# Modulation products of a two-block kernel: conditions stationary on four column groups instead of weights stationary

### What does this kernel compute?

```python
# block 1, with the condition c for the sequence and c_ctx for the context
mod_lat = silu(c) @ w_ada + b_ada            # 1024 -> 3 * 1024
mod_ctx = silu(c_ctx) @ w_ada + b_ada
sh_l, sc_l, g_l = split(mod_lat, 3)
p = (rmsnorm(h, norm_w) * (1 + sc) + sh) @ w_in    # for sequence and context
h = rmsnorm(h + g_l * mixer_output(p, ssd_bidir(p, ...)), final_norm_w)
# block 2, with its own condition c_2
shift, scale, gate = split(silu(c_2) @ w_ada_2 + b_ada_2, 3)
proj = (layer_norm(x) * (1 + scale) + shift) @ w_in_2
out = layer_norm(ALPHA * x + gate * (mix(proj) @ w_out_2)) * gain + bias
```

### Which lines change?

The three conditions are padded with zeros to 32 columns and become the stationary operand everywhere. A piece of weight is now 1 MB: four 128-deep slices of 512 columns. Each of its four products goes to its own group of 32 columns of the array (its own 32 PSUM partitions), and two pieces accumulate into one bank. ScalarE copies the bank to SBUF, and a further product with a constant matrix `add3` sums the four partial rows and turns them into columns. The early half is 8 pieces with 4 turns (of 4 products each); in the late half two pieces stand at chunks 0 and 1 of each of the eight blocks, and one turn stands behind every chunk from (UU, 2) to (ZP, 1). The order of the pieces on ScalarE and VectorE is adapted. The gates are turned to rows by one more transpose, and their store moves from block ZP to block ZP+2.

```diff
@@ SyncE
-                    sp.dma_start(wb[j % 3], a["wada"][j // 2 + KT * (j % 2)]).then_inc(a_in[j % 3], 16)
+                def load_ada(i):
+                    if i >= 2:
+                        sp.wait_ge(S["mod_used"], i - 1)
+                    sp.dma_start(early_w[i % 2], a["wada"][2 * EARLY_GROUPS[i // 2] + i % 2]).then_inc(a_in[i % 2], 16)
...
                 load_ada(0)
+                load_x(0)
                 load_ada(1)
-                load_x(0)
-                load_ada(2)
                 load_x(1)
-                for j in range(3, 16):
-                    load_ada(j)
-                    load_x(j - 1)
-                    if j in (10, 13):
-                        load_w(0 if j == 10 else 1)
-                for t in range(15, TT):
+                for i in range(2, 8):
+                    load_ada(i)
+                    load_x(i)
+                    if i == 5:
+                        load_w(0)
+                for t in range(8, TT):
                     load_x(t)
+                    if t == 12:
+                        load_w(1)
...
                     if b == ZP:
-                        sp.wait_ge(S["grow"], 1)
-                        sp.dma_start(a["gate_rows"][0:1, :], grow[0:1, CH:3 * CH]).then_inc(S["g_out"], 16)
-                        sp.dma_start(a["gate_rows"][1:2, 0:CH], grow[2:3, 3 * CH:4 * CH]).then_inc(S["g_out"], 16)
-                        sp.dma_start(a["gate_rows"][1:2, CH:2 * CH], grow[2:3, 0:CH]).then_inc(S["g_out"], 16)
-                        sp.wait_ge(S["g_out"], 48)
+                        sp.wait_ge(S["half_used"], 16)
...
+                    if b == ZP + 2:
+                        sp.wait_ge(S["grow"], 1)
+                        sp.dma_start(a["gate_rows"].rearrange("m (k p) -> (m k) p", p=P), late_rows[0:2 * KT, :]).then_inc(S["g_out"], 16)
@@ ScalarE
+                def early_rows_out(n):
+                    act.wait_ge(S["mod_used"], 2 * n + 2)
+                    act.activation(early_rows[n], PS[:, n, :], ACT.Copy).then_inc(S["mod_rows"], 1)
+                def load_late(i):
+                    if i >= 2:
+                        act.wait_ge(S["half_used"], i - 1)
                     else:
                         act.wait_ge(S["chunk"], chunks_before(UU))
+                    act.dma_start(late_w[i % 2], a["wada"][8 + i]).then_inc(l_in[i % 2], 16)
+                def late_rows_out(m):
+                    act.wait_ge(S["half_used"], 2 * (m // 4) + 2)
+                    if m >= 1:
+                        act.wait_ge(S["late_turned"], m)
+                    act.activation(late_rows[:], PS[:, 4 + m // 4 % 2, m % 4 * P:(m % 4 + 1) * P], ACT.Copy).then_inc(S["late_rows"], 1)
...
                     for c in range(nch(b)):
                         evacuate(b, c)
-                        if (b, c) in half_at and half_at[b, c] + 3 < 32:
-                            load_half(half_at[b, c] + 3)
+                        if (b, c) in late_at and late_at[b, c] + 2 < 16:
+                            load_late(late_at[b, c] + 2)
+                        if next_slot(b, c) in turn_at:
+                            late_rows_out(turn_at[next_slot(b, c)])
+                        if (b, c) == (ZP + 1, 1):
+                            act.wait_ge(S["gate_turned"], 1)
+                            act.activation(late_rows[0:2 * KT, :], PS[0:2 * KT, 7, 0:P], ACT.Copy).then_inc(S["grow"], 1)
@@ TensorE
-                        mm = pe.matmul(out[:, j, 0:3], weights[j % 3][:, q, :], sc3[:, q, :], start=(q == 0), stop=(q == KT - 1))
+                def mod_piece(sem, weights, i, bank):
+                    pe.wait_ge(sem[i % 2], 16 * (i // 2 + 1))
+                    for j in range(4):
+                        mm = pe.matmul(PS[32 * j:32 * (j + 1), bank, :], sc3[:, 4 * (i % 2) + j, :], weights[i % 2][:, j, :],
+                                       start=(i % 2 == 0), stop=(i % 2 == 1), skip_group_check=True)
                     return mm
+                def turn_early(n):
+                    pe.wait_ge(S["mod_rows"], n + 1)
+                    for q in range(4):
+                        mm = pe.matmul(PS[:, n, 4 * q:4 * q + 3], early_rows[n][:, q * P:(q + 1) * P], add3[:],
+                                       start=True, stop=True, skip_group_check=True)
+                    mm.then_inc(S["mod_turned"], 1)
...
+                def turn_late(m):
+                    if m == 0:
+                        pe.wait_ge(S["group_read"], groups_before(UU))
+                    pe.wait_ge(S["late_rows"], m + 1)
+                    pe.matmul(PS[:, 6 + m // 16, 4 * (m % 16):4 * (m % 16) + 3], late_rows[:], add3[:], start=True, stop=True,
+                              skip_group_check=True).then_inc(S["late_turned"], 1)
...
-                for j in range(16):
-                    if j % 2 == 0 and j >= 8:
-                        pe.wait_ge(S["mod"], j // 2 - 3)
-                    mod_first(j)
-                    if j >= 3:
-                        turn_x(j - 3)
+                for i in range(8):
+                    mod_piece(a_in, early_w, i, i // 2).then_inc(S["mod_used"], 1)
+                    if i in (3, 5, 7):
+                        turn_early((i - 3) // 2)
+                    turn_x(i)
+                turn_x(8)
+                turn_early(3)
+                turn_x(9)
...
+                        if (b, c) in late_at:
+                            late_piece(late_at[b, c])
+                        if (b, c) in turn_at:
+                            turn_late(turn_at[b, c])
@@ where the slots lie
-    half_at = {(UU + j // 4, j % 4): j for j in range(32)}
+    late_at = {(UU + i // 2, i % 2): i for i in range(16)}
+    turn_at = {(UU + m // 4 + (2 + m % 4) // 4, (2 + m % 4) % 4): m for m in range(32)}
+    next_slot = lambda b, c: (b, c + 1) if c < 3 else (b + 1, 0)
```

More of the change, by code:

```diff
@@ L131, in front @@
         work = sb("p1_work", [P, 3 * BW + TOK])
-        c3, sc3 = sb("c3", [P, KT, 3]), sb("silu_c3", [P, KT, 3])
+        c3, sc3 = sb("c3", [P, KT, 3]), sb("silu_c3", [P, KT, 32])
+        add3, late_rows, gate_cols = sb("mod_sum", [P, 3]), sb("mod_rows", [P, P]), sb("gate_cols", [P, 2 * KT])
         stat = sb("hm_stat", [P, 3, 2])
@@ L147, in front @@
         xTc = spare[:, KT * CTX:2 * KT * CTX].rearrange("p (k n) -> p k n", n=CTX)
[L148 to L151, removed]
+        PIECES_AT = {6: ((0, 0), (0, 1)), 7: ((0, 2), (0, 3)), 9: ((1, 0), (1, 1)), 10: ((1, 2), (1, 3), (0, 4)),
+                     11: ((0, 5), (0, 6), (0, 7)), 12: ((1, 4), (1, 5)), 13: ((1, 6), (1, 7), (2, 0)),
+                     14: ((2, 1), (2, 2), (2, 3)), 15: ((2, 4), (2, 5)), 16: ((2, 6), (2, 7)),
+                     17: tuple((3, q) for q in range(4)), 18: tuple((3, q) for q in range(4, KT)), 19: tuple((4, q) for q in range(KT))}
         PIECES = [p for n in sorted(PIECES_AT) for p in PIECES_AT[n]]
[L153 to L156, removed]
+        mod_bank = lambda n: PS[:, n, 0:16].rearrange("p (k c) -> p c k", c=4)[:, 0:2, :]
+        early_w = [t.rearrange("p (j m) -> p j m", m=CH) for t in (work[:, 6 * D:8 * D], spare[:, 0:2 * D])]
+        late_w = [spare[:, n * 2 * D:(n + 1) * 2 * D].rearrange("p (j m) -> p j m", m=CH) for n in range(2)]
+        early_rows = [spare[:, 2 * D + n * CH:2 * D + (n + 1) * CH] for n in range(4)]
+        EARLY_GROUPS = (0, 2, 1, 3)
         tiles = lambda t: t.rearrange("p (k n) -> p k n", n=P)
@@ L166, in front @@
         st_b = [acc[:, 2 * FD + n * CH:2 * FD + (n + 1) * CH] for n in range(2)]
-        psC2 = PS[:, 4, 0:64].rearrange("p (m c) -> p m c", c=4)
+        late_bank = lambda n, c: PS[:, 6 + n // 2, 32 * (n % 2):32 * (n % 2) + 32].rearrange("p (m c) -> p m c", c=4)[:, :, c]
         def turned_to(t, half):
@@ L176, in front @@
         k = kit
-        S = k.sems("p1_", ("c_in", "silu_c", "mod_used", "mod", "square", "root", "xn", "turned_x", "out_a", "out_v",
+        S = k.sems("p1_", ("c_in", "c_pad", "silu_c", "mod_used", "mod_rows", "mod_turned", "mod", "square", "root", "xn", "turned_x", "out_a", "out_v",
                            "hi", "lo", "w_hi", "w_lo", "chunk", "read", "conv", "act", "pool", "pads", "turned", "group_read",
-                           "tok_out", "act_out", "raw_out", "d_out", "inv_in", "half_used", "grow", "g_out", "b_in",
+                           "tok_out", "act_out", "raw_out", "d_out", "inv_in", "half_used", "late_rows", "late_turned", "gate_cols", "gate_turned", "grow", "g_out",
                            "mod2", "dt_sum", "dt_in", "ask", "exp", "adt", "acum", "acum_read", "wst_ready", "r_turned", "r_hi", "r_lo",
@@ L182, in front @@
         w_in = [k.sem(f"p1_w_loaded{n}") for n in range(2)]
-        a_in = [k.sem(f"p1_ada_loaded{n}") for n in range(3)]
-        l_in = [k.sem(f"p1_late_ada_loaded{n}") for n in range(3)]
+        a_in = [k.sem(f"p1_ada_loaded{n}") for n in range(2)]
+        l_in = [k.sem(f"p1_late_ada_loaded{n}") for n in range(2)]
```

(132 more changed lines are left out.)

### Where does the old version spend its time?

The page is one execution under the profiler, slowest core; times in us unless marked ns, Lnnn a source line. Parts: engine busy times, 40 slices in busy tenths (PEclk is TensorE's granted clock), DMA queues, the critical chain, the costliest instruction groups (busy, mean ns, idle before and its releaser), DMA issues. The chain is left out here.

```text
span 3366.8 us, 37793 instructions
## 1 busy us (share of the span) xinstructions
PE 3167.7 (94%) x14940; PEld 2516.1 (75%) x14940; DVE 1634.5 (49%) x1939; ACT 968.4 (29%) x1784; POOL 283.7 (8%) x165
## 2 busy tenths in 40 slices
PE   8999999997999969989999969999999799999898
PEld 8788888876888847767888858888877455555577
DVE  4645543576024426875444443244243565654365
ACT  4422221101210116643222231332223334433210
POOL 0000000000012222430000000000000201000012
PEclk9999999999999989999999979999999699999899
DMA  6122323332156665764333241232123312210242
GB/s 216 45 61 62 112 86 134 142 121 88 70 170 204 216 190 184 235 216 152 114 117 123 95 168 58 89 118 76 66 87 102 93 39 51 63 38 7 94 132 100
DMA packets 213150, 381.47 MB, mean 113 GB/s; under 512 B 18826, under 2 KB 140426, under 8 KB 205093
## 3 DMA queue, kind: packets, MB, share of 16 engines
q1 hardware_dynamic: 193382, 347.47, 31.9%
q10 hardware_dynamic: 17296, 26.88, 2.3%
q0 software_dynamic: 2336, 5.21, 0.7%
HBM read 250.29 MB, written 129.08 MB: 113 GB/s over the span
## 5 line engine op out<-in xcount | busy, mean ns | idle before, releaser
L670 PE MATMUL p_ps<-hmT_hi,p_w_hi 128*128 128x512 f32 x1312 | 524.9, 400 | 18.6 <-ACT p_work L375 15.7
L670 PE MATMUL p_ps<-hmT_lo,p_w_hi 128*128 128x512 f32 x1312 | 511.7, 390 | 0.0
L670 PE MATMUL p_ps<-hmT_hi,p_w_lo 128*128 128x512 f32 x1280 | 500.3, 391 | 0.0
L1754 PE MATMUL p_ps<-h2T_hi,p_w_hi 128*128 128x512 f32 x800 | 328.5, 411 | 23.2 <-DVE h2T_lo L1611 23.1
L1754 PE MATMUL p_ps<-h2T_lo,p_w_hi 128*128 128x512 f32 x800 | 315.0, 394 | 0.0
L670 PEld LDWEIGHTS p_ps<-hmT_hi,p_w_hi 128*128 128x128 f32 x1312 | 247.2, 188 | 73.8 <-issue 20.1
L1754 PE MATMUL p_ps<-h2T_hi,p_w_lo 128*128 128x512 f32 x768 | 300.5, 391 | 0.0
L670 PEld LDWEIGHTS p_ps<-hmT_lo,p_w_hi 128*128 128x128 f32 x1312 | 247.3, 189 | 49.6
L670 PEld LDWEIGHTS p_ps<-hmT_hi,p_w_lo 128*128 128x128 f32 x1280 | 240.8, 188 | 51.5
L1916 PE MATMUL t_psO<-t_prob,t_v 128*65 128x512 f32 (+3 forms) x640 | 261.1, 530 | 0.9
L1973 ACT ACTIVATE t_prob<-t_psS 128x1024 f32<-128x1024 f32 (+1 forms) x160 | 150.1, 938 | 300.6 <-PE t_psS L1904 178.0
(11 more groups left out here) (374 smaller groups left out, 5688.0 us busy)
## 6 DMA issues: line engine op xcount, KB each, us to landing
p_w_raw<-in_w_in SPq DMA_DIRECT2D x66, 512.0 KB, 6.1
p_spare<-scratch_xs_tok SPq DMA_DIRECT2D x34, 512.0 KB, 4.4
p_spare<-in_wada ACTq DMA_DIRECT2D x32, 512.0 KB, 5.6
scratch_xs_tok<-p_work SPq DMA_DIRECT2D x8, 1152.0 KB, 6.1
p_work<-scratch_b_tok SPq DMA_DIRECT2D x34, 256.0 KB, 4.9
p_work<-in_wada SPq DMA_DIRECT2D x16, 512.0 KB, 4.7
p_work<-in_x SPq DMA_DIRECT2D x16, 512.0 KB, 3.6
scratch_dT<-p_work SPq DMA_DIRECT2D x8, 1024.0 KB
```

What stands on the lines that cost most here:

```text
L670: mm = pe.matmul(PS[:, c, 0:width], wt[n][:, q, :], xx[:, q, cols], start=(q == 0 and j == 0), stop=(q == KT - 1 and j == len(terms) - 1))
L1754: mm = pe.matmul(ps[:, c, :], wt[n][:, q, :], xx[:, q, c * CH:(c + 1) * CH], start=(q == 0 and j == 0), stop=(q == KT - 1 and j == len(ter ...
```

### What were the times without the change?

| | before |
|---|---|
| median of 3 runs | 3359.81 us (3358.94 to 3363.55) |
| the profiled execution, time and span | 3368.82 us, 3366.8 us |
| TensorE matmul busy | 3167.7 us (94% of the span) |
| VectorE, ScalarE, GpSimd busy | 1634.5, 968.4, 283.7 us |
| first chunk product of block 0 starts (TensorE, timeline) | 84.10 us |
| VectorE busy from 78 us to the end of the last piece | without a gap over 0.4 us, until 121.1 us |
| `pool`, duration for windows 2, 4, 8, 16 | 10.0, 15.2, 20.3, 25.0 us |
| `pool`, first start and last start | 561.87 us, 771.26 us |
| idle time of chunk products until ScalarE's reading at block ZP (L375) | 15.7 us, once |

### What was predicted before the run?

VectorE's remaining pieces and copies were to bound the early stage, averaging plus 13.4 us each late period. Terms: -7 early, +7 until the last averaging, +7 at block ZP, about 2 for idle stretches: 3369 us, range 3350 to 3388.

### Did it help?

The kernel now needs 0.83% more time.

The changed kernel took 3390.97 us (median of 3 runs, 3386.73 to 3391.35) against 3359.81 us; the ratio is 1.0083, with a 95% interval of 1.0070 to 1.0097, so it is slower by 24 to 33 us. The profiled execution has a span of 3389.3 us against 3366.8. That of the kernel before (3368.82 us) was 9 us longer than the kernel's median, so the profiles show 22.5 us of the difference and the medians 31.

A forecast was written before the change was run, and what follows sets the result against it.

The forecast's parts named there:

- The main cause: Late stage: the turn behind chunk 1 needs ScalarE's copy, made after reading chunk 0, which waits for averaging; 13.4 us follow.
- The mechanism of the late stage: Late stage: period becomes averaging plus 13.4 us, 28.6, 33.7 and 38.4 us for windows 4, 8, 16, against 29 to 32.
- The last averaging: End of the late stage's averagings: it comes about 7 us later, +7.
- the two narrowest windows: Late stage, narrowest averaging windows: a gain of 2 us a block.
- The order of two chunks behind the wait for constants: Block ZP: the wait that ended at 806.9 us now stands ahead of chunks 2 and 3, +12 us.
- The loads of the constants: Block ZP: the loads behind the last averaging start 5 us earlier, -5 us.
- the clock after a wait: Idle stretches: about 2 us added to the sum.
- The step that failed: Early stage: VectorE has some 59 us of work after tile 8; the stage ends about 7 us earlier, -7.
- The price of a piece: Early stage: a piece of eight passes takes 2.1 us, between 1.0 and 3.8, more while the engine is slow.
- The forecast's rival: Four groups truly stream at once: early stage gains 17 us, narrow windows 5 more, about 3350 us; chance of faster 0.22.
- 1.0 us for four at once: Early stage: a piece of eight passes, about 0.48 us each, costs 1.0 us if four run at once.

### Why was the prediction right in its direction and too small in its size?

The forecast was 3369 us, 3350 to 3388, against 3359.81 us before: +9 us. The median came out at 3390.97 us, 3 us above that range.

**The main cause, as forecast.** In the late stage each turn (the product that sums the four partial rows and makes columns of them) needs a copy by ScalarE. That copy stands in ScalarE's order behind the reading of a chunk, and that reading waits for VectorE's averaging. TensorE works in order too, so the last two chunks of a block, which used to run beside the averaging or just behind it, now start only when it is over. TensorE waited 63.4 us for these copies, and the stage ended 18.7 us later than before although TensorE's busy time in it was 26 us less (233.6 us against 259.5, from 540 us to the end of the stage). With the copies and turns moved to where TensorE waits 0.4 us at most, and not one instruction fewer, the kernel took 3351.18 us, about 40 us less than the changed one and 0.34% less than the kernel before. With the wait alone put into the old kernel, that one lost 45 us.

**The mechanism of the late stage held, its sum with some luck.** The periods, from the start of one averaging to the next, were forecast as averaging plus 13.4 us for averaging windows of 4, 8 and 16: 28.6, 33.7 and 38.4 us. They were 28.7 to 30.3, 35.3 to 36.4, and 40.4 us. The last averaging was to come 7 us later by this and came 9.8 us later, 9.4 without what the early stage had added. Two errors partly cancel in it: the wide periods were longer than forecast, but the two narrowest windows, which were to gain 2 us a block, gained 3.9 (25.2 us against 29.1). The order of two chunks behind the wait for constants was to cost 12 us and cost 11.6, and with the last four turns alone moved out of that wait the kernel took 3378.19 us. The loads of the constants were to start 5 us earlier against the averaging and gave back 2.7 us (+9.8 became +7.1).

**What was mis-sized there: the clock after a wait.** The forecast added 2 us in all for idle stretches. TensorE waited six times, and behind five of these waits the next chunk took 1.6 to 2.6 us longer than behind the sixth, 9.5 us in all. In the changed kernel the granted clock right behind a wait of 3.37 us, behind another of 3.37 us, behind one of 8.42 us, and behind the one of 13.08 us with the 10 us that follow it, was (each line: window in us, length, busy us and count of PE, PEld, DVE, ACT, POOL, then PEclk, DMA share, GB/s)

```profile
626.20:629.20 3.00, 3.00 (x11) 2.42 (x12) 0.20 (x1) 0.69 (x2) 0.00 (x0) 0.73 0.97 322
656.50:659.50 3.00, 3.00 (x14) 2.51 (x15) 0.17 (x1) 0.66 (x2) 0.00 (x0) 1.00 0.96 314
690.20:694.20 4.00, 4.00 (x10) 3.23 (x11) 0.57 (x1) 0.71 (x2) 0.00 (x0) 0.50 0.99 352
766.00:771.00 5.00, 4.49 (x12) 3.62 (x13) 0.73 (x1) 1.23 (x4) 0.00 (x0) 0.51 0.84 312
771.00:781.00 10.00, 10.00 (x47) 8.28 (x46) 0.00 (x0) 1.47 (x5) 0.00 (x0) 1.00 0.01 3
```

About 0.5 is the lower of the engine's two levels, 1.2 GHz, and 1.00 the upper, 2.4 GHz; 0.73 is a mean over both. In the last two windows passes of 512 columns started 0.43 us apart at the lower level and 0.23 us apart at the upper, so chunk 2 took 7.4 us and chunk 3 5.6 us.

**The step that failed: 7 us from the early stage.** VectorE was to end its last piece 7 us earlier and ended it 0.4 us later. The forecast reckoned VectorE's remaining work after the eighth tile and let it run without gaps. But with only 10 tiles turned ahead of the first chunk product instead of 13, each later turn stood on TensorE behind a product that waited for VectorE's pieces, and VectorE then waited for the turn, once by way of ScalarE: 5.0, 2.9 and 0.9 us in the trace. With three more tiles turned ahead, VectorE was done at 111.4 us instead of 121.6, and the kernel took 3383.79 us. The gain existed; the new order of turns had spent it. The price of a piece was too high as well (2.1 us forecast, 1.06 us in the trace) and that changed nothing, as TensorE did not set the end of this stage.

**How four column groups run.** The forecast's rival was that four groups truly stream at once, which was to give 17 us in the early stage and 5 us in the narrow windows, 3350 us in all. Its condition was met: at the upper clock the eight passes of a piece have records of 0.59 to 0.62 us each, and all eight lie within 1.06 us, so passes of several groups run at once; the eight weight loads, 0.11 us each, took 0.16 us together. The Trainium skill, "TensorEngine Tiling (Array Packing)", Key Properties, says that different tiles can execute weight loads and products in parallel. The trace agrees. Most of the 5 us came too (1.9 us more than forecast in each of the two narrow blocks), but not the early gain, for the reason above. The forecast's 1.0 us for four at once is close by luck: the 0.48 us for a pass that it was worked out from is the mean record of a row that mixes shapes (0.53 us for its 512 columns alone) and is a float32r product of one instruction, not a float32 product of two.

**Not foreseen and not settled: 6 us in attention.** That code is not touched. Yet attention lasts 482 to 483 us in all kernels with the change and 476 us in all without it; its small loads on GpSimd's queue land in 2.9 to 3.5 us (median) instead of 1.7 to 1.8, and TensorE waits 4.4 us longer for them. A load that the change had taken off that queue was put back, and attention stayed at 482.8 us; in the old kernel it was taken off, and attention stayed at 476.0 us. So that load is not the cause, and what is stays open.

**The sum.** Forecast: -7 early, +7 until the last averaging, +7 from there to the end of the late stage, +2 for the clock, +9 us in all. Measured in the profiled executions: +0.4, +9.4 and +8.9 us, the clock within them, then +6.3 in attention and -2.5 in stretches before and behind it, +22.5 us in all; by the interval of the ratio it is 24 to 33 us. The early stage missed by about 7, the late stage by 2, attention by 6.

### What carries over to other kernels?

When work is moved between engines, write down each engine's order around it and ask, for every new wait, what stands ahead of the awaited instruction in its own queue; a copy of 0.3 us behind the wrong wait turned a gain of 13 us (3351 us, against 3364 for the kernel before in the same set of runs) into a loss, although TensorE had 59 us less to do. An engine that could run ahead of a slow stage loses this with a single dependency on something issued behind that stage. Busy time saved on an engine counts only as far as that engine sets the end of the stage.

### What did the runs show of the hardware that was not expected?

Small loads of 8 KB on GpSimd's queue landed in 1.7 to 1.8 us (median) in all three kernels without the change and in 2.9 to 3.5 us in all five with it, in a stage whose code is the same. A stage that no edit touches can so differ by 6 us of 476. The changed kernel with an unrelated load added still shows it (3.5 us, attention 482.8 us).

Of two waits of TensorE of the same length, 3.37 us, one was followed by 3 us at a mean granted clock of 0.73 and the other by 3 us at 1.00.
